# Small input transfers moved from ScalarE's queue to SyncE's, behind the second column block, in a two-layer decoder trunk

### Which function is being tuned?

```python
h = rms_norm(x, attn_norm[0])
z = h @ w_in                                   # 256x1024 @ 1024x3072
mq, mk, mv, dq, dk, dv = jnp.split(z, EVEN_SPLITS, axis=-1)
# rotary embedding on mq, mk, dq, dk
lam = exp(sum(lq1 * lk1)) - exp(sum(lq2 * lk2)) + lam_init
a = softmax(s1) - lam * softmax(s2)            # differential heads only
o_b = rms_norm(a @ v, subln_g) * (1.0 - lam_init)
```

### What was edited?

ScalarE issues only the three transfers that the projections need. The other 13 go to SyncE's queue, behind block 1 of `w_in` and ahead of the first expert weights. Block 0 of `w_in` comes in four transfers of two chunks each instead of two of four. Lambda's reductions stand behind the rotary work of all blocks on VectorE, ScalarE's Exp for it stands behind ScalarE's part of the projections, and VectorE's last two lambda operations stand at step 4 of the attention.

```diff
--- before.py
+++ after.py
@@ -189,7 +189,7 @@
 
 
         x_loaded = [sem("x0_loaded"), sem("x1_loaded")]
-        smalls_loaded, w_in_first = sem("smalls_loaded"), [sem("w_in_first0"), sem("w_in_first1")]
+        smalls_loaded, w_in_first = sem("smalls_loaded"), [sem(f"w_in_first{i}") for i in range(4)]
         gcol_loaded = sem("gcol_loaded")
         stream_loaded = [sem("stream_loaded0"), sem("stream_loaded1")]
 
@@ -360,6 +360,21 @@
                                      down_dram[l, q * LANES + e, :, :, 512 * n:512 * n + 512]
                                      ).then_inc(dn_loaded[parity][n], 16)
 
+            def small(dst, src, **kw):
+                sp.dma_start(dst, src, **kw).then_inc(smalls_loaded, 16)
+
+            def load_smalls():
+
+                for k, v in enumerate((ev_lambda_q1, ev_lambda_k1, ev_lambda_q2, ev_lambda_k2)):
+                    small(lamv[:, k, :], v[0].partition_broadcast(P))
+                small(gsub[:, :], ev_subln.rearrange("a p -> p a"), allow_slow_non_contiguous=True)
+                load_router(sp, 0)
+                small(gq[:, :], od_q_norm[0].rearrange("(c p) -> p c", p=P), allow_slow_non_contiguous=True)
+                small(gkv[:, :], od_kv_norm.rearrange("a p -> p a"), allow_slow_non_contiguous=True)
+                for l in L2:
+                    small(br[:, l, 0:NG], moe_b_group[l].partition_broadcast(P))
+                    small(br[:, l, NG:], moe_b_expert[l].partition_broadcast(P))
+
             w_in = ev_w_in[0].rearrange("(p c) n -> p c n", c=C)
             w_in_sb = [s.rearrange("p (c n) -> p c n", c=C) for s in stream_raw]
 
@@ -373,13 +388,14 @@
                 if n >= 2:
                     sp.wait_ge(z_ready, 2 * (n - 1))
                 if n == 0:
-                    for h in range(2):
-                        sp.dma_start(w_in_sb[0][:, 4 * h:4 * h + 4, :], w_in[:, 4 * h:4 * h + 4, 0:512]
+                    for h in range(4):
+                        sp.dma_start(w_in_sb[0][:, 2 * h:2 * h + 2, :], w_in[:, 2 * h:2 * h + 2, 0:512]
                                      ).then_inc(w_in_first[h], 16)
                     sp.dma_start(xs[:, 1, :], x_dram[:, 1, :]).then_inc(x_loaded[1], 16)
                 else:
                     load_stream(n % 2, w_in_sb[n % 2], w_in[:, :, 512 * n:512 * n + 512])
                 if n == 1:
+                    load_smalls()
                     load_gu(0, 0, 0, 0, (0,))
                 if n == 2:
                     load_gu(0, 0, 0, 0, (1,))
@@ -546,8 +562,8 @@
                         elif i >= 4:
                             pe.wait_ge(v_ready, v_items.index(i - 4) + 1)
                         for c in range(C):
-                            if i == 0 and c % 4 == 0:
-                                pe.wait_ge(w_in_first[c // 4], 16)
+                            if i == 0 and c % 2 == 0:
+                                pe.wait_ge(w_in_first[c // 2], 16)
                             if i == 0 and c == 6:
                                 transpose_x(0, 1)
                             m = mm(ps[4 + i % 4][:, :], hT[:, c, P * t:P * t + P], w[n % 2][:, c, :],
@@ -1079,27 +1095,15 @@
 
 
 
-            def small(dst, src, **kw):
-                act.dma_start(dst, src, **kw).then_inc(smalls_loaded, 16)
-
-            act.dma_start(gcol[:, 0::2, :], attn_norm.rearrange("l (p c) -> p l c", c=C)).then_inc(gcol_loaded, 16)
-            for dst, src in ((gcol[:, 1::2, :], ffn_norm.rearrange("l (p c) -> p l c", c=C)),
-                             (rope[:, :, :], rope_tab.rearrange("(t p) f -> p t f", p=P))):
-                act.dma_start(dst, src).then_inc(early_loaded, 16)
-            load_router(act, 0)
-            for k, v in enumerate((ev_lambda_q1, ev_lambda_k1, ev_lambda_q2, ev_lambda_k2)):
-                small(lamv[:, k, :], v[0].partition_broadcast(P))
-            small(gsub[:, :], ev_subln.rearrange("a p -> p a"), allow_slow_non_contiguous=True)
-            small(gq[:, :], od_q_norm[0].rearrange("(c p) -> p c", p=P), allow_slow_non_contiguous=True)
-            small(gkv[:, :], od_kv_norm.rearrange("a p -> p a"), allow_slow_non_contiguous=True)
-            for l in L2:
-                small(br[:, l, 0:NG], moe_b_group[l].partition_broadcast(P))
-                small(br[:, l, NG:], moe_b_expert[l].partition_broadcast(P))
+            for dst, src, landed in ((gcol[:, 0::2, :], attn_norm.rearrange("l (p c) -> p l c", c=C), gcol_loaded),
+                                     (gcol[:, 1::2, :], ffn_norm.rearrange("l (p c) -> p l c", c=C), early_loaded),
+                                     (rope[:, :, :], rope_tab.rearrange("(t p) f -> p t f", p=P), early_loaded)):
+                act.dma_start(dst, src).then_inc(landed, 16)
 
             square_sums(0)
+            project0()
             act.wait_ge(lam_sum, 1)
             A(lexp, lsum, ACT.Exp).then_inc(lam_exp, 1)
-            project0()
             attention(0)
             act.wait_ge(mso_ready, 1)
             A(rso, mso, ACT.Sqrt).then_inc(rso_ready, 1)
@@ -1200,6 +1204,8 @@
 
             def attention(l):
                 for s in range(NSTEP + 1):
+                    if l == 0 and s == 4:
+                        difference_weight()
                     if s < NSTEP:
                         k = s % 4
                         dve.wait_ge(s_ready, NSTEP * l + s + 1)
@@ -1397,19 +1403,26 @@
                     dve.wait_ge((comb0_done, comb_done)[t][l], jobs)
                     V.tensor_copy(xs[:, t, 512:D], ps[2 * t + 1][:, :]).then_inc(xr[2 * l + 2][t], 1)
 
+            def lambda_sums():
+
+                dve.wait_ge(smalls_loaded, 16 * SMALLS)
+
+                for k in range(2):
+                    V.tensor_tensor_reduce(lamv[:, 2 * k, :], lamv[:, 2 * k, :], lamv[:, 2 * k + 1, :], 1.0, 0.0, ALU.mult,
+                                           ALU.add, lsum[:, k:k + 1])
+                V.tensor_scalar(gsub[:, :], gsub[:, :], 1.0 - LAM_INIT, None, ALU.mult).then_inc(lam_sum, 1)
+
+            def difference_weight():
+
+                dve.wait_ge(lam_exp, 1)
+                link(V.tensor_tensor(nlam, lexp[:, 1:2], lexp[:, 0:1], ALU.subtract))
+                link(V.tensor_scalar(nlam, nlam, -LAM_INIT, None, ALU.add))
+
             link(V.memset(lgp, -BIG))
             norm(0)
-            dve.wait_ge(smalls_loaded, 16 * SMALLS)
-
-            for k in range(2):
-                V.tensor_tensor_reduce(lamv[:, 2 * k, :], lamv[:, 2 * k, :], lamv[:, 2 * k + 1, :], 1.0, 0.0, ALU.mult,
-                                       ALU.add, lsum[:, k:k + 1])
-            V.tensor_scalar(gsub[:, :], gsub[:, :], 1.0 - LAM_INIT, None, ALU.mult).then_inc(lam_sum, 1)
-            dve.wait_ge(lam_exp, 1)
-            link(V.tensor_tensor(nlam, lexp[:, 1:2], lexp[:, 0:1], ALU.subtract))
-            link(V.tensor_scalar(nlam, nlam, -LAM_INIT, None, ALU.add))
             dve.wait_ge(consts, 1)
             project0()
+            lambda_sums()
             attention(0)
 
             dve.wait_ge(sso_ready, 2)
```

### What did one profiled run look like?

One profiled execution on the slowest core, in us unless ns is written; L12 is line 12 of the kernel. 1 busy time (PEld: TensorE's weight loads), 2 busy tenths in 40 slices (PEclk: granted clock), 3 DMA queues, 4 the chain that ended last, 5 costly groups with the idle time before them and its releaser, 6 DMA issues.

```text
span 740.6 us, 9842 instructions
## 1 busy us (share of the span) xinstructions
PE 633.8 (86%) x3460; PEld 299.7 (40%) x3461; DVE 197.8 (27%) x734; ACT 169.4 (23%) x407; POOL 11.7 (2%) x22
## 2 busy tenths in 40 slices
PE   6599999998969668599699999999999595699685
PEld 3244466555414224144145556455344142244141
DVE  0320256334211111121114556162212121112113
ACT  0301047422101002002014476233202001102003
POOL 3000000000000000000000100000000000000000
PEclk9799999999999989899799999999999898989899
DMA  9388593514899999999999738541499999999993
GB/s 321 99 319 310 193 332 123 227 35 193 338 397 419 405 407 418 400 401 422 400 383 394 325 116 263 227 166 62 185 406 415 402 419 404 407 406 412 401 404 132
DMA packets 69898, 231.21 MB, mean 312 GB/s; under 512 B 11120, under 2 KB 11120, under 8 KB 53232
## 3 DMA queue, kind: packets, MB, share of 16 engines
q1 hardware_dynamic: 65264, 230.46, 79.6%
q10 hardware_dynamic: 4608, 0.43, 0.5%
HBM read 229.82 MB, written 1.05 MB: 312 GB/s over the span
## 4 chain that ended last, share of the span: by engine, by line
PE 51%; SPq 22%; DMA 16%; DVE 4%; ACTq 3%; ACT 2%; issue 2%; DVEq 0%
SPq L359 21%; DMA weights<-in_moe_w_down 14%; PE ps L553 9%; PE ps L651 7%; PE ps L834 7%; PE ps L851 6%; PE ps L822 3%; PE ps L867 3%; DMA weights<-in_moe_w_up 2%; ACTq L1083 2%; PE ps L600 2%; PE ps L573 2%; PE ps L738 2%; PE ps L599 1%; PE ps L616 1%
## 5 line engine op out<-in xcount | busy, mean ns | idle before, releaser
L851 PE MATMUL ps<-weights,scr 128*32 128x512 f32 x544 | 82.2, 732 | 72.6 <-DMA weights<-in_moe_w_down 69.8
L834 PE MATMUL ps<-weights,scr 128*32 128x512 f32 x1088 | 120.3, 594 | 2.3 <-DMA weights<-in_moe_w_up 2.3
L553 PE MATMUL ps<-weights,hT 128*128 128x512 f32 x160 | 74.0, 620 | 11.0 <-DVE hT L1143 9.3
L822 PEld LDWEIGHTS ps<-scr,vh 128*128 128x128 f32 x544 | 63.2, 192 | 9.8 <-issue 8.6
L822 PE MATMUL ps<-scr,vh 128*128 128x128 f32 x544 | 63.7, 275 | 0.9 <-issue 0.9
L834 PEld LDWEIGHTS ps<-weights,scr 128*32 128x32 f32 x1088 | 33.8, 110 | 75.6 <-issue 73.9
L851 PEld LDWEIGHTS ps<-weights,scr 128*32 128x32 f32 x544 | 16.1, 124 | 118.2 <-DMA weights<-in_moe_w_down 80.3
L867 PE MATMUL ps<-scr 128*128 128x512 f32 x136 | 63.8, 612 | 0.0
L651 PE MATMUL ps<-weights,hT 128*128 128x512 f32 x128 | 59.4, 595 | 0.0
L553 PEld LDWEIGHTS ps<-weights,hT 128*128 128x128 f32 x160 | 31.4, 201 | 48.9 <-issue 36.7
L520 PE MATMUL ps<-xs,ident 128*128 128x512 f32 x80 | 42.2, 617 | 0.0
(11 more groups left out here) (216 smaller groups left out, 602.7 us busy)
## 6 DMA issues: line engine op xcount, KB each, us to landing
weights<-in_moe_w_gate SPq DMA_DIRECT2D x64, 1024.0 KB, 14.7
weights<-in_moe_w_up SPq DMA_DIRECT2D x64, 1024.0 KB, 16.6
weights<-in_moe_w_down SPq DMA_DIRECT2D x128, 512.0 KB, 11.6
weights<-in_ev_w_in SPq DMA_DIRECT2D x5, 2048.0 KB, 8.8
weights<-in_ev_w_out SPq DMA_DIRECT2D x2, 2048.0 KB, 8.0
weights<-in_od_w_out SPq DMA_DIRECT2D x2, 2048.0 KB, 12.0
weights<-in_ev_w_in SPq DMA_DIRECT2D x2, 1024.0 KB, 7.9
weights<-in_od_w_in SPq DMA_DIRECT2D x1, 1664.0 KB, 6.8
```

What stands on the lines that cost most here:

```text
L553: m = mm(ps[4 + i % 4][:, :], hT[:, c, P * t:P * t + P], w[n % 2][:, c, :], start=(c == 0), stop=(c == C - 1), skip_group_check=True)
L822: m = mm(ps[4 + c // 4][:, P * (c % 4):P * (c % 4) + P], hp[:, t, P * c:P * c + P], pick[:, t].rearrange("p e s -> p (e s)"), start=(t == ...
L834: m = mm(ps[6][SLOTS * e:SLOTS * e + SLOTS, :], xgT[:, c, SLOTS * e:SLOTS * e + SLOTS], w_gu[:, GU_AT[half][e // 2], e % 2, :, c, :], star ...
L851: m = mm(ps[4 + n][SLOTS * e:SLOTS * e + SLOTS, :], hidT[:, c, SLOTS * e:SLOTS * e + SLOTS], w_dn[:, DN_AT, e, c, 512 * n:512 * n + 512], ...
```

### How long did it take before?

| what | value |
|---|---|
| time, median | 745.42 us |
| span of the profiled execution | 740.6 us, 9842 instructions |
| TensorE matmul busy | 633.8 us (86%) |
| VectorE / ScalarE busy | 197.8 us (27%) / 169.4 us (23%) |
| DMA over the span | 231.21 MB, mean 312 GB/s |
| ScalarE's DMA queue (q10) | 4608 packets, 0.43 MB, 0.5% of the engines' span |
| chain that ended last | PE 51%, SyncE's queue 22%, DMA 16%, DVE 4%, ScalarE's queue 3%, ACT 2% |

### What did the forecast say?

ScalarE's program order was taken to bound the kernel's start: 16 transfer issues until 22.75 us, ahead of its first square sum. 9.3 + 2.6 + 0.5 - 0.5 = 11.9 us; 745.4 - 11.9 = 733.5 us, range 729.5 to 741 us.

### Faster or slower?

The kernel now needs 1.8% less time.

The changed kernel takes 730.27 us (median of four runs, 729.8 to 730.55), the kernel before 744.31 us (median of four): a ratio of 0.9824, 95% interval 0.9803 to 0.9845. One run of the kernel before, at 1065.13 us, was disturbed: the ratio leaves it out, while the median of 744.31 us has it in, so the two medians divided give 0.9811 and not the ratio (the other three runs took 743.15, 743.19 and 745.42 us). By the ratio the gain is 13.1 us (0.0176 x 744.31), and the interval spans 11.5 to 14.7 us. The two profiled executions span 740.6 and 728.4 us, 12.2 us apart.

What follows compares the result with a forecast made beforehand.

Steps and rivals of the forecast that it cites:

- the likeliest case: Whole kernel: time within 2% of the kernel before, chance 0.73; faster by over 2% had 0.22, slower by over 2% 0.05.
- The gap, 9.3 us: TensorE between tiles 0 and 1 of block 0: its wait until 26.85 us goes, gaining 9.3 us.
- The lower clock, 2.6 us: Tile 1's product of block 0, behind the gap: full clock instead of 0.75, gaining 2.6 us.
- Quarter loads, +0.5 us: First products on block 0: up to 0.8 us of the 1.6 us wait gained, 0.5 us in the sum.
- Lambda's Exp, -0.5 us: Just before the attention: Exp's table load (1.28 us) loses up to 1 us, 0.5 us in the sum.
- SyncE's queue: Start of kernel: thirteen transfers must be issued before block 2 is asked for, near 24.5 us; first expert weights have slack.
- The feared case: SyncE's queue held far beyond 24.5 us, blocks 2 and 3 late, TensorE standing with dropped clock: 750 us; no own chance given.
- The carry to the end: After the start: TensorE's progress releases later expert loads, so the whole remainder moves forward; no size of its own.

### Why was the prediction right, and which of its terms were not?

**The main cause.** ScalarE's program issued thirteen small transfers, which nothing in the projections needs, ahead of its first square sum. The issues kept it until 22.75 us. VectorE held the second half of the transposed input (hT of tile 1) back behind that sum, and TensorE stood for 9.34 us, with 2.6 us of slower work behind it. With the small transfers put back ahead of the square sums, and all else as changed, the kernel took 744.27 us, a ratio of 1.0009 (0.9988 to 1.0029) to the kernel before: in the changed kernel the whole gain hangs on that order. With them still on ScalarE's queue but behind the square sums it took 729.83 us, and the changed kernel 730.27 us: the other queue adds nothing that the runs can tell. With VectorE's order alone changed, so that it no longer waits for the sum there, and every transfer where it was, the kernel before took 734.15 us, a ratio of 0.9862: 9.6 us less than its 743.79 us in that session. So the large wait was VectorE's wait for the sum, and not a lack of bandwidth.

**The time.** 733.5 us was forecast, 730.27 us measured, inside the range of 729.5 to 741 us and near its lower end. The forecast gain was 11.9 us; the ratio gives 13.1 us (11.5 to 14.7) and the traces 12.2 us. Of the 3.2 us between forecast and measurement, 1.2 us are thus gain, and the rest lies in the start of the sum: 745.42 us was taken for the kernel before, while two of the three runs of it in the ratio took 743.15 and 743.19 us. It was luck that two terms of the sum, +0.5 us for the quarter loads and -0.5 us for lambda's Exp, cancelled; what is left of it, 9.3 + 2.6 us, is what was found. That it would stay within 2% was the likeliest case and came true, by the ratio of 0.9824; the interval's lower end, 0.9803, lies close to that bound.

**The gap, 9.3 us.** Right: 9.34 us before, none after.

**The lower clock, 2.6 us.** Right. The product that followed the gap had a granted clock of 0.75 and took 9.50 us. Granted 1.00 throughout, it takes 6.91 us: 2.6 us.

**Quarter loads, +0.5 us.** Loading the first weight block in four parts instead of two was to start the products earlier. Mis-sized in the pair of traces, which show a loss of 0.3 us. TensorE before, then after:

```profile
7.98 6.93 PE L553 MATMUL ps<-weights,hT 128*128 128x512 f32 x12 [1.63 <-DMA weights<-in_ev_w_in]
14.74 1.05 PE L530 MATMUL ps<-ident,xs 128*128 128x128 f32 x8
15.63 1.88 PE L553 MATMUL ps<-weights,hT 128*128 128x512 f32 x4
26.85 16.32 PE L553 MATMUL ps<-weights,hT 128*128 128x512 f32 x32 [9.34 <-DVE hT L1143]
```
```profile
7.18 8.03 PE L569 MATMUL ps<-weights,hT 128*128 128x512 f32 x12 [0.79 <-DVE hT L1147]
15.04 1.05 PE L546 MATMUL ps<-ident,xs 128*128 128x128 f32 x8
```

Products began at 7.18 instead of 7.98 us, but the first twelve matmul records took 8.03 us instead of 6.93 us, and the transposes behind them came 0.30 us later than before. The weight loads of these products are 0.86 us apart at first and 0.43 us from some moment on, though the granted clock in the profile reads 1.00 over both. This moment varied from run to run: 11.3 us in the kernel before, 12.5 us in the changed one, 10.5 us with the small transfers behind the sums. So an earlier start may only buy more records at the slower spacing, which was not shown. With that block in halves the changed kernel took 730.75 us and its third block was asked for 0.40 us later: 0.4 to 0.5 us in favour of the quarters, which the runs don't resolve. The Trainium skill, "TensorE: Matmul & The Clock Gate", Part 1, says that the number of slow matmuls at the start varies between runs of the same kernel. By that, the 1.1 us by which the first twelve records differ need no cause in the change; the traces agree, as even kernels that start within 0.1 us of each other (7.13 and 7.18 us) took 7.00 and 8.03 us for them, and two with the block in halves, started at 7.98 and 7.99 us, took 6.93 and 7.62 us.

**Lambda's Exp, -0.5 us.** Up to 1 us was to be lost as ScalarE's Exp for lambda now stands just before the attention. Wrong; nothing was lost. ScalarE's table load of 1.28 us did come just before the attention, at 87.78 us, but ScalarE's delay never reached TensorE: the shift against before is 11.63 us at the issue of block 2 and 11.62 us at the issue in the attention. The step had taken a delay of ScalarE for one of the kernel, though TensorE still had products of the last value block to run between the scores (87.05 to 88.77 us behind the first, and 89.42 to 91.14 us behind the second). Keeping lambda early in the changed kernel gave 730.40 us: its late place wasn't needed, as even so VectorE's first rotary product was ready 1.8 us before TensorE came to it.

**SyncE's queue.** That the small transfers would be issued before the third weight block (block 2) was asked for: right. The thirteen issues held SyncE from 4.59 to 20.93 us, block 2 was issued at 24.71 us when its slot came free, and TensorE had no gap. The feared case, 750 us, needed that queue to be held beyond this moment, and 2.8 us were left (21.89 to 24.71).

**The carry to the end.** That the rest of the kernel would move forward whole: right. The shift is 11.63 us at the expert weights issued at 163.50 us before (151.87 us after) and 12.2 us at the end. In sum, the traces give 9.34 + 2.6 - 0.3 = 11.6 us in the first 25 us, and 0.6 us arise behind 163.50 us, where the shift varies between 11.5 and 12.2 us. Nothing was tried to explain those 0.6 us, nor the further microsecond between the traces and the timed ratio. The kernel before ranges from 741.65 to 747.32 us over 13 runs in one session, so a single execution of it can differ from its median by that much.

### What carries over to other kernels?

An issue of a transfer holds its engine, here for up to 9.67 us for one small transfer: on an engine that also computes, issue what the first computation doesn't need behind that computation, on whichever queue. Before moving transfers, follow the wait back by one more engine. Here hT of the second tile needed no square sum at all, and its order on VectorE alone was worth 9.6 us. Both remedies act on one gap: the changed kernel has none left for the other to remove, though no run combined them. Price a delay on a side engine by the slack of the engine that sets the end, not by its own length.

### What was not expected of the hardware?

The same thirteen issues took very different times by when and in which order they were made. On ScalarE's queue from 2.37 us on they took 20.4 us; from 16.20 us on, behind the square sums, they took 10.7 us, and on SyncE's queue from 4.59 us on 16.4 us. The size does not set it: a single issue held ScalarE for 9.67 us, for the 1 KB of `od_q_norm`, while the issue of the first lambda vector (32 KB written) took 6.44 us in the kernel before, 2.63 us in the changed one and 0.35 us behind the square sums. The expert router's 128 KB landed 21.1 us after its issue in the kernel before and 5.9 us with the issues behind the square sums. Traffic that is under way does not explain it alone either. Behind the square sums seven issues took 0.35 to 0.86 us each while the core's transfers moved 418 GB/s (16.20 to 20.09 us), and then `od_q_norm` took 3.65 us while they moved 184 GB/s (20.09 to 23.74 us). That transfer, which gathers single elements, took 1.53 to 9.67 us in all seven kernels. What holds an issue was not tested and stays open.

The Trainium skill, "DMA: Bandwidth & Descriptors", section "Issuing engines are not separate DMA queues", says that the choice of engine saves only the time of initiating a transfer, usually small relative to the transfer. These runs agree that the choice of queue brought nothing by itself (729.83 us on ScalarE's against 730.27 us on SyncE's). They differ on the size: the time of initiating, 20.4 us of ScalarE for 0.3 MB, was what the kernel waited for.

A gap of TensorE costs more than its length. 9.34 us of standing brought 2.6 us of slower work behind it, and the 2.62 us that remained with VectorE's order changed alone brought 1.7 us, at a granted clock of 0.81. With the small transfers put back ahead of the square sums, 11.38 us brought 1.9 us (the product behind it took 8.80 instead of 6.91 us, at 0.81). Over these three the cost behind a gap does not grow with its length.
